# Block transposes and sums on VectorE, with four gathering matmuls per group, in place of 128 TensorE transposes

## The edit

A finished accumulator is now transposed by VectorE in 32x32 blocks into `turned`, and VectorE sums the 32 elements of each block row into `sums`: 16 partial sums per partition, four for each 128 columns, which lie in four quarters of the partitions. When all eight samples of a group are there, a new plan entry "gather" lets TensorE add and place them with four matmuls of 32 columns against shifted views of a constant matrix `fold`, and ScalarE copies the 128x32 result to where it is used. In the plan a "do" takes 1.4 us of VectorE's room and no time of TensorE, and each pair of samples counts 2.2 units more (the units themselves count 1 or 1.4), so that the units are spread anew over the same slots; the "fin" jobs come at the earliest two slots after the last sum.

```diff
     put(9, "mem", "rstd")
     put(10, "mem", "spread")
     put(11, "consts")
+    put(24, "fold")
     put(20, "lambda")
     for k, s in enumerate((6, 7, 11, 25)):
         put(s, "xs", k, 0.2)
...
     order[at:at] = order_late[1]
     order += tail
     cost = lambda kind, what: 1.4 if kind == "dk" and what[0] >= WINDOW else 1.0
-    n_units = sum(cost(*o) for o in order if o[0] in ("dk", "dv"))
+    fold_cost = 2.2
+    n_units = sum(cost(*o) for o in order if o[0] in ("dk", "dv")) + fold_cost * len(PAIRS)
     first, end = DONE[AT["qd", 1, 1]] + 4, DONE[AT["gw", 3, 0]] - 2
     room = [max(0.3, 1.5 * span[s] - load[s]) for s in range(n_slots)]
     total = sum(room[first:end])
...
             g, p = what
             for j in range(2):
                 summed[g, 2 * p + j] = s + j + (2 if g < WINDOW else 1)
-                put(summed[g, 2 * p + j], "do", (g, 2 * p + j), 0.0, 0.45)
+                put(summed[g, 2 * p + j], "do", (g, 2 * p + j), 1.4)
+            if p == DB // 2 - 1:
+                put(summed[g, DB - 1] + 2, "gather", g, 0.0, 0.45)
+            done += fold_cost
         else:
             g, b, t = what
             while s < end - 1 and passed + room[s] < done * total / n_units:
...
             slots[s].append((kind, what))
             keys_end[g] = s
             done += cost(kind, what)
-    fin0 = max(summed[WINDOW, DB - 1], DONE[AT["vw", 3, 0]] + 2)
+    fin0 = max(summed[WINDOW, DB - 1] + 2, DONE[AT["vw", 3, 0]] + 2)
     for k in range(3):
         put(max(fin0 + (0, 3, 5)[k], DONE[AT["gw", 3, 0]] + (0, 0, 1)[k]), "fin", k, 0.8)
     assert STEPS[-1][3] + 3 < IN_END - 4 and fin0 + 5 < IN_END - 10
...
     for j in range(len(T_SPLITS)):
         put(IN_END + T_SPLIT_AT[j], "T", ("split", j))
 
-    rank = {"store": 9, "ynat": 5.5, "norm": 8, "evac": 0, "part": 0, "sum": 0, "P": 1, "B": 2, "D": 3, "C": 4, "A": 5, "do": 7, "dk": 8, "dv": 8}
+    rank = {"store": 9, "ynat": 5.5, "norm": 8, "evac": 0, "part": 0, "sum": 0, "P": 1, "B": 2, "D": 3, "C": 4, "A": 5, "do": 7, "gather": 7, "dk": 8, "dv": 8}
     used = {"tb": 1, "ob": 0, "sb": 0}
     bank = {"consts": "tb", "lambda": "ob", "nat": "tb", "ynat": "tb", "qrows": "tb", "kvrows": "tb", "A": "sb", "B": "tb", "C": "ob", "D": "tb"}
     out = []
...
                 banks = ("", "tb", "ob", "ob", "")[what[1]]
             if kind == "fin":
                 banks = "ob" if what == 1 else ""
-            if kind == "do":
+            if kind == "gather":
                 banks = free[-1]
                 free.reverse()
             use = {}
...
 Q_STORE = {0: 0, 1: 1, MEMORY: 2, WINDOW: 3}
 UNITS = [(s, kind == "dv", what) for s, jobs in enumerate(PLAN) for kind, what, _ in jobs if kind in ("dk", "dv")]
 UNIT_AT = {(value, unit): i for i, (_, value, unit) in enumerate(UNITS)}
+DO_AT = {what: i for i, what in enumerate(what for jobs in PLAN for kind, what, _ in jobs if kind == "do")}
 LANDED = []
 for _i, (_, _value, (_g, _b, _tile)) in enumerate(UNITS):
     _before = LANDED[_i - PAGE_RING] if _i >= PAGE_RING else 0
...
         tmp = early("tmp", [P, H, DB])
         r_diag = early("r_diag", [P, 2, P])
         r_mem = early("r_mem", [P, N_MEM])
+        turned = nc.alloc_sbuf_tensor_at("turned", [P, 512], F32, offset=at_sum[0] - 4 * 512)
+        sums = early("sums", [P, 4, DB, KT])
+        fold = early("fold", [P, 3 * SIDE + P])
         w_kept = nc.alloc_sbuf_tensor_at("w_kept", [P, 4 * TWICE, 2, 4 * P], F32R, offset=base)
         w_hi = sb("w_hi", [P, SPLIT_RING, 4 * P], F32R)
         w_lo = sb("w_lo", [P, SPLIT_RING, 4 * P], F32R)
...
         s_qbc = [sem("q_bc_loaded0"), sem("q_bc_loaded1")]
         s_page = [sem(f"page_loaded{i}") for i in range(PAGE_RING)]
         s_unit = sem("unit_done")
+        s_vturn, s_vsum, s_fold = sem("values_turned"), sem("values_summed"), sem("fold_set")
         s_dsm, s_dexp = sem("decode_softmax_dve"), sem("decode_exp")
         s_dprod = sem("new_key_products")
         s_fin, s_finp = sem("decode_out_dve"), sem("decode_out_rstd")
...
             engine.wait_ge(s_tfull, USE["ynat", before]["tb"] + 1)
             engine.wait_ge(s_ys, YS_AT[before] + 1)
 
-        def turned_bank(what):
-
-            use = USE["do", what]
+        def gather_bank(g):
+
+            use = USE["gather", g]
             if "tb" in use:
                 return t_ps, s_tfull, s_tfree, use["tb"]
             return o_ps, s_ofull, s_ofree, use["ob"]
...
                     out_ready(use)
                     nc.tensor.matmul(o_ps[:, 0:32], ones[:, :], L1[:, 0:32], start=True, stop=True).then_inc(s_ofull, 1)
 
-            def turn_values(g, b):
-
-                i = PAIRS.index((g, b // 2))
-                pe.wait_ge(s_unit, UNIT_AT[True, (g, b, G_TILES[g] - 1)] + 1)
-                bank, full, free, n = turned_bank((g, b))
+            def gather(g):
+
+                pe.wait_ge(s_fold, 1)
+                pe.wait_ge(s_vsum, DO_AT[g, DB - 1] + 1)
+                bank, full, free, n = gather_bank(g)
                 if n:
                     pe.wait_ge(free, n)
-                for k in range(4):
-                    last = nc.tensor.transpose(bank[:, k * P:(k + 1) * P], v_acc[:, 2 * (i % 2) + b % 2, k * P:(k + 1) * P], ident[:, :])
+                for q in range(P // SIDE):
+                    at_q = (P // SIDE - 1 - q) * SIDE
+                    cols = sums[:, g, :, :].rearrange("p b (k q) -> p q k b", q=P // SIDE)[:, q]
+                    last = nc.tensor.matmul(bank[:, 0:32].rearrange("p (k b) -> p k b", b=DB), fold[:, at_q:at_q + P], cols,
+                                            start=(q == 0), stop=(q == P // SIDE - 1))
                 last.then_inc(full, 1)
 
             pe.wait_ge(s_ident, 16)
...
                         sample_rows((v_s if what else k_s)[:, :, :].rearrange("p t b -> p (t b)"), 96, use)
                     elif kind == "soft":
                         soft(*what, use)
-                    elif kind == "do":
-                        turn_values(*what)
+                    elif kind == "gather":
+                        gather(what)
                     elif kind == "fin" and what == 1:
                         pe.wait_ge(s_fin, 1)
                         out_ready(use)
...
                         src = tall[q * SIDE:(q + 1) * SIDE, 1, 0:SEQ].rearrange("p (t d) -> p t d", d=SIDE)
                         act.dma_start(value_blocks[kind][q, :, :, j, :], src).then_inc(s_vout, 16)
 
-            def sum_values(g, b):
-
-                bank, full, free, n = turned_bank((g, b))
+            def gather_out(g):
+
+                bank, full, free, n = gather_bank(g)
                 act.wait_ge(full, n + 1)
-                for k in range(4):
-
-                    dst = cat_t[:, 3 * H + k, SEQ + b:SEQ + b + 1] if g == MEMORY else o_s[:, 4 * g + k, b:b + 1]
-                    turned = bank[:, k * P:(k + 1) * P]
-                    last = nc.scalar.activation(turned, turned, ACT.Identity, accum_out=dst)
-                last.then_inc(free, 1)
+                dst = cat_t[:, 3 * H:4 * H, SAMPLE] if g == MEMORY else o_s[:, 4 * g:4 * g + 4, :]
+                nc.scalar.activation(dst, bank[:, 0:32].rearrange("p (k b) -> p k b", b=DB), ACT.Copy).then_inc(free, 1)
 
             def step_exp(t):
                 kind, h, i, _ = STEPS[t]
...
                         store_blocks(what)
                     elif kind == "A":
                         step_exp(what)
-                    elif kind == "do":
-                        sum_values(*what)
+                    elif kind == "gather":
+                        gather_out(what)
                     elif kind == "P":
                         step_probs(what)
                     elif kind == "B":
...
                     dve.wait_ge(s_zfree[n % 2], n // 2 + 1)
 
                     dve.wait_ge(s_ofree, USE["C", LAST_STEP["mem", 3]]["ob"] + 1)
-                    _, _, free, last_use = turned_bank((WINDOW, DB - 1))
+                    _, _, free, last_use = gather_bank(WINDOW)
                     dve.wait_ge(free, last_use + 1)
                     out = cat_t[:, cat_slot(kind, h, c), :]
                     nc.vector.scalar_tensor_tensor(out, out, 0.5, slot, ALU.mult, ALU.mult).then_inc(s_gated, 1)
...
                 if t == 0 and i >= 2:
 
                     before_g, before_p = PAIRS[i - 2]
-                    _, full, _, n = turned_bank((before_g, 2 * before_p + b % 2))
-                    dve.wait_ge(full, n + 1)
+                    dve.wait_ge(s_vturn, DO_AT[before_g, 2 * before_p + b % 2] + 1)
                 dve.wait_ge(s_page[slot], LANDED[done[0]])
                 if t:
 
...
                         last = nc.vector.scalar_tensor_tensor(acc[:, seg], pages[:, slot, seg], a, acc[:, seg], ALU.mult, ALU.add)
                 last.then_inc(s_unit, 1)
                 done[0] += 1
+
+            def sum_values(g, b):
+
+                i, n = PAIRS.index((g, b // 2)), DO_AT[g, b]
```

(20 more changed lines are left out.)

## What the kernel has to compute

```python
# q, k_new, v_new: one new token of each of 8 samples; caches of 1024 (or 256) tokens
p = jax.nn.softmax(jnp.concatenate([s_past, s_new], axis=-1), axis=-1)
a = p[:, :, 0] - lam * p[:, :, 1]
return (jnp.einsum('bhqk,bkhd->bqhd', a[..., :past], v_past)     # differential heads
        + jnp.einsum('bhqk,bkhd->bqhd', a[..., past:], v_new))
...
outs.append(jnp.einsum('bhqj,bqjhd->bqhd', p, vg))               # dilated window
...
return jnp.einsum('bhsm,bmhd->bshd', p, mv)                      # memory tokens
```

## The kernel as it stood

| | |
|---|---|
| median of 3 runs | 1013.88 us (1013.75 to 1014.51) |
| the profiled execution | 1014.17 us, span 1012.4 us |
| granted TensorE clock over the span | 0.997 |
| VectorE busy | 736.5 us (73%) |
| ScalarE busy | 430.1 us (42%) |
| chain that ended last | PE 86%, DVE 5%, ACT 3%, issue 2%, DMA 2% |
| transposes of `v_acc` on TensorE | 128, between 400.5 and 767 us |
| sums on ScalarE | 128, each about 256 ns and 182 ns for reading its accumulator |

### Its profile

One profiled execution on the slowest core, in us unless ns is written; L12 is line 12 of the kernel. 1 busy time (PEld: TensorE's weight loads), 2 busy tenths in 40 slices (PEclk: granted clock), 3 DMA queues, 4 the chain that ended last, 5 costly groups with the idle time before them and its releaser, 6 DMA issues.

```text
span 1012.4 us, 23935 instructions
## 1 busy us (share of the span) xinstructions
PE 990.6 (98%) x8007; PEld 970.2 (96%) x8007; DVE 736.5 (73%) x2711; ACT 430.1 (42%) x1145; POOL 55.4 (5%) x122
## 2 busy tenths in 40 slices
PE   7999999999999999999999999999999999999995
PEld 7999999999989999999999999999999999999995
DVE  6682267777888877878777677577774795688874
ACT  6762222222323323343433544225665364555552
POOL 0100000000000000000000000000002000000002
PEclk9999999999999999999999999999999999999998
DMA  9963289999988978878776787998772524334424
GB/s 282 301 178 110 69 262 277 301 270 276 253 223 263 272 219 257 232 217 235 226 221 184 208 250 176 232 316 258 213 215 67 147 74 152 99 105 136 125 84 169
DMA packets 298872, 206.46 MB, mean 204 GB/s; under 512 B 62976, under 2 KB 252022, under 8 KB 298102
## 3 DMA queue, kind: packets, MB, share of 16 engines
q1 hardware_dynamic: 247598, 197.52, 65.5%
q10 hardware_dynamic: 51152, 7.42, 4.4%
HBM read 193.12 MB, written 11.76 MB: 202 GB/s over the span
## 4 chain that ended last, share of the span: by engine, by line
PE 86%; DVE 5%; ACT 3%; issue 2%; DMA 2%; ACTq 1%; POOL 0%; DVEq 0%; SPq 0%; POOLq 0%
PE z L1141 67%; PE z L1167 8%; PE s_ps L1200 2%; PE o_ps L1237 1%; DVE w_lo L1734 1%; ACT w_hi L1395 1%; DVE pages L1936 1%; PE s_ps L1073 1%; PE s_ps L1205 1%; PE t_ps L1227 1%; PE o_ps L1242 1%; DMA pages<-in_cache_k_diff_dram 1%; PE t_ps L1187 1%; PE o_ps L1246 1%; PE o_ps L1286 1%
## 5 line engine op out<-in xcount | busy, mean ns | idle before, releaser
L1141 PE MATMUL z<-act_hi,w_hi 128*128 128x260 f32 (+1 forms) x2048 | 440.1, 291 | 0.7 <-DVE w_lo L1734 0.7
L1141 PE MATMUL z<-act_hi,w_lo 128*128 128x260 f32 (+1 forms) x2048 | 422.5, 283 | 0.0
L1141 PE MATMUL z<-act_lo,w_hi 128*128 128x260 f32 (+1 forms) x2048 | 421.7, 282 | 0.0
L1141 PEld LDWEIGHTS z<-act_hi,w_hi 128*128 128x128 f32 x2048 | 321.8, 189 | 6.5 <-issue 2.1
L1141 PEld LDWEIGHTS z<-act_lo,w_hi 128*128 128x128 f32 x2048 | 319.8, 188 | 0.0
L1141 PEld LDWEIGHTS z<-act_hi,w_lo 128*128 128x128 f32 x2048 | 319.6, 188 | 0.0
L1734 DVE TENSOR_TENSOR w_lo<-w_raw,w_hi 128x512 fp32r<-128x512 f32 x302 | 206.6, 687 | 118.5 <-ACT w_hi L1395 117.9
L1395 ACT ACTIVATE w_hi<-w_raw 128x512 fp32r<-128x512 f32 x302 | 186.7, 627 | 242.1 <-PE z L1141 172.1
L1936 DVE CUSTOM_DVE_ANT_0 pages<-pages,q_bc 128x128 f32<-128x128 f32 x640 | 144.2, 286 | 31.9 <-DMA pages<-in_cache_k_win_dram 14.5
L1965 DVE SCALAR_TENSOR_TENSOR v_acc<-pages,dec_a,v_acc 128x256 f32<-128x256 f32 x224 | 94.1, 477 | 1.5 <-DMA pages<-in_cache_v_diff_dram 1.4
L1529 ACT ACTIVATE probs<-probs,st_n 128x128 f32<-128x128 f32 (+3 forms) x48 | 26.8, 558 | 81.6 <-DVE st_n L1875 81.1
(11 more groups left out here) (235 smaller groups left out, 1099.5 us busy)
## 6 DMA issues: line engine op xcount, KB each, us to landing
w_raw<-in_w_in_dram SPq DMA_DIRECT2D x224, 256.0 KB, 4.7
pages<-in_cache_k_diff_dram SPq DMA_DIRECT2D x128, 256.0 KB, 5.1
pages<-in_cache_v_diff_dram SPq DMA_DIRECT2D x128, 256.0 KB, 3.7
w_raw<-in_w_out_dram SPq DMA_DIRECT2D x64, 256.0 KB, 3.0
w_raw<-in_w_mem_kv_dram SPq DMA_DIRECT2D x32, 256.0 KB, 7.0
cat<-in_x_prompt_dram SPq DMA_DIRECT2D x8, 1024.0 KB, 6.8
q_bc<-q_rows_dram SPq DMA_DIRECT2D x32, 256.0 KB, 6.8
pages<-in_cache_mem_k_dram SPq DMA_DIRECT2D x16, 256.0 KB, 6.6
```

Source lines behind the costliest of these rows:

```text
L1141: last = nc.tensor.matmul(zb[:, bank, 0:b - a], lhs[:, w], rhs[:, kt, a:b], start=(kt == 0 and m == 0), stop=(kt == KT - 1 and m == 2))
```

## Forecast, written ahead of the run

TensorE was taken to bound the kernel, busy 990.6 of 1012.4 us. 1013.9 less 10.8 us of TensorE work plus 1.5 us for late halves gave about 1004.6 us, range 1000 to 1009.5 us.

## On the chip

Run time went up by 2.7%.

The changed kernel took 1041.89 us (median of 6 runs, 1039.3 to 1043.78) against 1013.82 us of the kernel before: 1.0269 times the time, 95% interval 1.0256 to 1.0281, 28 us slower. The profiled execution took 1043.73 us, its span is 1041.9 us.

What follows compares the result with a forecast made beforehand.

Steps and rivals of the forecast that it cites:

- a few late halves: Weights' low halves, made just ahead of TensorE, come late as key and value units pack denser: 1 to 2 us lost.
- Roughly 95 us of idle time between 400 and 770 us to take them: VectorE, 70 to 80 per cent busy there, has room for the added transposes and sums, some 45 us with waits.
- the sum's 0.7 us: One added VectorE sum over 512 elements was put at about 0.7 us, since one over 256 took 0.42.
- the gain that was forecast: Whole kernel: from 1013.9 us, 10.8 us less TensorE work and 1.5 us given back, to about 1004.6 us.
- 10.8 us of TensorE work: Net TensorE saving, all on the path: 32 transpose blocks removed (11 to 14 us), 16 small matmuls added (about 1.8 us).
- the gathers: On TensorE, 16 added matmuls of 32 columns at 0.09 us, plus four returns to the stream: about 1.8 us.
- The other side: Denser key units and 45 us on VectorE delay low halves and gathers in key and value phases: 1017 us; slower 0.08.

Runs made afterwards that it cites:

- all three kernels with the new spacing: The changed kernel (1041.89 us), the kernel before with only the new spacing (1050.99 us), the changed kernel with at most two units per slot from the memory keys on (1032.24 us).

## Looking back

### Why the prediction was wrong

**The main cause of the 28 us is the new spacing of the key and value units, not the sums.** With nothing but the spacing put into the kernel before, it took 1051.0 us against 1014.0; with the sums on VectorE and the old spacing it took 1014.2. The plan charges each unit against the room that its slots have, and the new charge packs the early units closer, so that they run out before the memory and window queries exist; what the plan then owes lands in the first slot allowed, ten key units in one and eight in another, where there had been one or two. Putting just these two piles into the kernel before made it 1044.6 us. In a pile each sample waits for a query broadcast that can be loaded only when an earlier sample is done (the loading queue stood 18.5 us for that at the first pile), VectorE works its queue in order, and the low halves and softmax terms behind the pile are late: TensorE stood still for 16.8 and 6.4 us. After the first of these stops a pair of projection matmuls took 0.43 us from start to start instead of 0.24 (granted clock 0.55 between 580 and 590 us, near the lower of its two levels, 1.2 of 2.4 GHz). The Trainium skill, "TensorE: Matmul & The Clock Gate", section "What's actually happening", says that the clock is throttled when the engine has been idle and released by activity; the trace agrees (that low clock follows 16.8 us without a matmul, and the pairs are back at 0.24 us from 589.14 us on). The third part, 6.2 us at 242 to 257 us, came with the denser key units: VectorE waited 15.7 us for key pages between 190 and 266 us where it had waited 1.7, and ScalarE 18.9 us for weights. It is there in all three kernels with the new spacing (5.2 to 6.2 us) and in none with the old; that the page loads are what makes it is read from these waits and was not tried by a run.

**"The plan also packs the key and value units some ten per cent denser ... I expect a few late halves: 1 to 2 us given back": the step that failed.** It took the spacing for an even densification. The program fixes the place of each unit, and the units' earliest slots are in the diff's own function; counting units per slot would have shown ten in one. The even part cost 6.2 us in the stretch at 242 us, where waits for loads, which the prediction didn't weigh, stand; the uneven part cost 24.7 us in the two slots' stretches.

**"Roughly 95 us of idle time between 400 and 770 us to take them": failed too.** The size of the added work was right (44.5 us against some 45; the 0.42 us from which the sum's 0.7 us was scaled is a mean over two shapes, the one with 256 elements took 0.62 us, so that 0.686 us was measured is in part luck). But idle time is of use only where the work falls. Half of the sums fall about one to a slot into the last 17 slots of the value phase, some 70 us. With the old spacing VectorE was busy 39.4 of 40 us there, TensorE lost 7.4 us, and the kernel ended at 1014.2 us, no gain at all. When the 16 late sums were cut to 128 of 512 columns, which leaves the rest of them out, it took 1005.75 us. Under the new spacing the same 16 sums stand in 23 slots, and the stream gains 4.7 us in that stretch. So the worth of the change depends on the spacing: with the new one on both sides, sums on VectorE took 1041.9 us against 1051.0 for transposes on TensorE, 9.1 us less and about the gain that was forecast; which waits made up those 9.1 us was not taken apart.

**TensorE bounds the kernel, and the removed transposes are on the path: right.** The stream of projection matmuls gets ahead where transposes are gone and VectorE keeps up; with the 16 late sums cut short the kernel is 8.5 us faster than before. The forecast was 10.8 us of TensorE work, 9.3 after late halves; the term that was too small is the gathers. Each of the four matmuls runs as two records, and four gathers cost about 3.6 us, not 1.8.

**The other side, "each slot of the key and value phases losing 0.1 us, in all over 13 us: 1017 us", was named, but with the wrong form and less than half the size.** It put the loss at 0.1 us in each slot. The loss is not spread so: 31 us of it fall into three short stretches.

What stays open: the loading queue's own waits in the first pile are nearly all for the broadcast's condition (18.5 us, against 0.5 us for a free page buffer), but a run that lifts it, with a third broadcast buffer for instance, was not made, nor one with a spacing that keeps the early units where they were and thins only the late stretch.

### What to carry to other kernels

When a change alters a cost in a static plan, lay the two plans side by side and count the work per slot: a schedule that keeps a running debt, as this one does, can pay it all at once in the first slot that a data dependence allows. On an engine that works its queue in order, one crowded slot can cost the bounding engine nearly its whole length (here 16.8 us of a pile of 18.8 us), however idle the averages look. Work moved to an engine with spare time must be weighed against the idle time of the slots where it falls, and the relief and the new spacing are worth a run each by themselves.

### What the runs showed of the hardware

After TensorE had stood for 16.8 us, the starts of two pairs of projection matmuls were 0.43 us apart instead of 0.24, at a granted clock of 0.55 in that stretch, and later 0.24 again. An f32 matmul of 32 columns shows as two matmul records, and the eight records of a gather are 0.10 to 0.11 us apart (0.80 to 0.89 us for eight). VectorE transposes 128x512 f32 in 32x32 blocks in 0.705 us and sums it to 16 columns in 0.686 us. For the block transpose the Trainium skill, "VectorE: DVE Perf Modes", section "The three transpose paths", says that VectorE transposes within 32x32 blocks only; that is why the partial sums of this kernel lie in four quarters and need the gather.
